# A two-layer decoder trunk: moved pooling, fold and norm sums, and first weights loaded as fp32 and rounded on the chip

### What is the reference?

```python
# D = 1024, sequence 2048, 2 layers, 256 memory tokens; per layer l:
h = rmsnorm(x, norm_mix_g[l])
proj = h @ w_in[l]                       # pooling a, q, k, v, forget gate, gating z, 3 gates
logf = log_sigmoid(f + b_forget[l])      # 8 heads of 64
y_a = pool_mixer(a, pool_w[l], pool_scale[l]) @ w_branch_a[l]
#     group g of 4: trailing mean over (2, 4, 8, 16) tokens minus the token,
#     a 64 x 64 map per group, a scale per channel
y_b = forgetting_attention(q, k, v, logf) @ w_branch_b[l]
y_c = spatial_gating(gelu(z)) @ w_branch_c[l]
merged = ga * y_a + gb * y_b + gc * y_c  # gates: sigmoid, per channel
x = x + merged @ w_out[l]
x = x + cross_attention(rmsnorm(x), rmsnorm(mem)) @ w_xo[l]    # 4 heads of 256
x = x + square(relu(rmsnorm(x) @ w_ff1[l])) @ w_ff2[l]         # d_ff = 4096
# at the end: rmsnorm(x, final_norm_g)
```

### What was edited?

- The q, k and v weights of layer 0's first two column blocks come as fp32 through SyncE's queue, between the tiles of x, into staging room (the four unused weight slots and the T tiles). VectorE rounds the first piece to bf16, GpSimd the other five. Other weight loads into those slots wait for the rounding.
- x is loaded in pieces of two chunks, except in tile 0, and the waits between its tiles are gone.
- In layer 0 the units of the first norms are woven at half their former spacing.
- Nine norms (QUADS) add their squares in fours: the pair sums stay fp32 in T tiles, VectorE adds two of them, and two matmuls by ones instead of four follow.
- The pooling difference comes one beat later, and the next pooling two beats later.
- The fold comes after the three gates (and the turn) of its block, not before the third; in that block the branches go in the order 1, 2, 0.
- The relu tiles of all four groups of the channel MLP use the Tf tiles, where groups 1 to 3 shared the T tiles with the norms.

```diff
+        self.staged = [s("staged%d" % i) for i in range(6)]
+        self.drounded, self.grounded = s("drounded"), s("grounded")
...
+    stage = [at("stage", [128, 8, 128], F32, a) for a in (WS + 12288, WS + 16384, WS + 20480, WS + 24576, TB, TB + 4096)]
...
+    for i in range(4):
+        t_free[i] = (s.grounded, 4 + i // 2)
...
-        norm_of[n] = (src, gcol, dst, ready, tw, pair, dst_free, 4 if pair else 8)
+        norm_of[n] = (src, gcol, dst, ready, tw, pair, dst_free, 8 if not pair else 2 if n in QUADS else 4)
...
-                Tr.take(("nsq", n, i), s.gsum if pair[i // 2] == "pool" else s.dsum, (n, i // 2))
+                if norm_of[n][7] == 2 and i % 2 == 0:
+                    Tr.take(("nsq", n, i), s.dsum, (n, "quad", i // 4))
+                else:
+                    Tr.take(("nsq", n, i), s.gsum if pair[i // 2] == "pool" else s.dsum, (n, i // 2))
...
+    def nsum(n, j):
+        Sqr.take((n, j), s.pnorm, (n, j))
+        step("nsum", n, j)
...
+        q, o, w = (0.8, 1, 3) if n[:2] == ("mix", 0) else (1.6, 2, 6)
+        if norm_of[n][7] == 2:
+            units = [(2.4, lambda: nsq(n, 0, 2)), (2.4, lambda: (nadd(n, 0, 1), nsq(n, 2, 4))), (2.4, lambda: nadd(n, 1, 2)),
+                     (2.4, lambda: (nsum(n, 0), nsq(n, 4, 6))), (2.4, lambda: (nadd(n, 2, 3), nsq(n, 6, 8))), (2.4, lambda: nadd(n, 3, 4)),
+                     (3, lambda: nsum(n, 1)), (8, lambda: nmm(n, 0, 2))]
+        elif norm_of[n][5]:
             units = [(3.4, lambda: nsq(n, 0, 2))] + [(3.4, lambda i=i: (nadd(n, i - 1, i), nsq(n, 2 * i, 2 * i + 2))) for i in (1, 2, 3)]
             units += [(3.4, lambda: nadd(n, 3, 4)), (4, lambda: nmm(n, 0, 4))]
         else:
-            units = [(1.6, lambda: nsq(n, 0, 2)), (1.6, lambda: nsq(n, 2, 4))]
-            units += [(1.6, lambda i=i: (nmm(n, i, i + 1), nsq(n, i + 4, i + 5) if i < 4 else None)) for i in range(8)]
+            units = [(q, lambda: nsq(n, 0, 2)), (q, lambda: nsq(n, 2, 4))]
+            units += [(q, lambda i=i: (nmm(n, i, i + 1), nsq(n, i + 4, i + 5) if i < 4 else None)) for i in range(8)]
 
         def mean():
             step("nrs", n)
             held.discard(bank["norm", n][0])
             ended[bank["norm", n][0]] = len(plan)
-        return units + [(0, mean)] + [(2 if dc else 6, lambda dc=dc: step("nout", n, dc)) for dc in range(8)]
+        return units + [(0, mean)] + [(o if dc else w, lambda dc=dc: step("nout", n, dc)) for dc in range(8)]
...
+    QUADS = [("xat", 0, 0), ("xat", 0, 1), ("xat", 1, 0), ("xat", 1, 1), ("mix", 1, 0), ("mix", 1, 1), ("mix", 1, 2), ("fin", 0, 0), ("fin", 1, 0)]
...
-            return [[("p1", l, fc, t, 0)], [("p1", l, fc, t, 1)]], [[], [("psum", l, fc, t)], [], [], [("pdiff", l, fc, t)]]
+            return [[("p1", l, fc, t, 0)], [("p1", l, fc, t, 1)]], [[], [("psum", l, fc, t)], [], [], [], [("pdiff", l, fc, t)]]
...
-                self.pooled = at + 3
+                self.pooled = at + 5
...
-            step("consts")
             run_with(qkv(l, 0, 0, low4) + forget(l, 0), sides(mix_norm(0, 1, fb)))
             step("init", l, 1)
             step("gvw", l)
             step("poolw", l)
             run_with(qkv(l, 1, 0, low4, "qk") + qkv(l, 0, 1, low4) + qkv(l, 1, 0, low4, "v") + forget(l, 1), sides(mix_norm(0, 2, fb)))
+            step("consts")
...
-                    if j % 2 == t == 0 and br == 2:
-                        take(every8, ("fold", l, j // 2), s.fold, (l, j // 2))
-                        step("fold", l, j // 2)
                     take(every8, ("gate",) + e, s.sig, e)
                     Txr.take(("gate",) + e, s.added if br == 1 else s.merged, (l, j, t))
                     step("gate", *e)
                 if j == t == 0:
                     take(every8, ("turn", l, 3, 3), s.ao, (l, 3, 3))
                     step("turn", l, 3, 3)
-                for br in range(3):
+                if j % 2 == t == 0:
+                    take(every8, ("fold", l, j // 2), s.fold, (l, j // 2))
+                    step("fold", l, j // 2)
+                for br in (1, 2, 0) if j % 2 == t == 0 else (0, 1, 2):
...
-            (Tfr if fg == 0 else Tr).take(("ff1",) + e, s.hid, e)
+            Tfr.take(("ff1",) + e, s.hid, e)
...
+    step("wf", 0)
+    steps(*[("round", i) for i in range(6)])
...
+    BY_DVE = (0,)
...
+                if kk == 2:
+                    e.wait_ge(s.dsum, (n, "quad", j))
...
+                if l == 0 and hc < 2:
+                    i6 = 3 * hc + "qkv".index(what)
+                    e.wait_ge(s.drounded if i6 in BY_DVE else s.grounded, i6)
+                else:
+                    e.wait_ge(s.w2nd[i] if hc % 2 else s.w[i], name)
...
+            if k == "round" and st[1] in BY_DVE:
+                i = st[1]
+                e.wait_ge(s.staged[i], 0)
+                copy(wsq[i % 3][:, i // 3, :, :], stage[i][:, :, :]).then_inc(s.drounded.sem, s.drounded.up(i))
...
+            elif k == "nsum":
+                n, j = st[1:]
+                tw, pair = norm_of[n][4:6]
+                out = sq[freed(Sqr.got[n, j])]
+                for half in range(2):
+                    e.wait_ge(s.gsum if pair[2 * j + half] == "pool" else s.dsum, (n, 2 * j + half))
+                tt(out=out[:, 0:tw], in0=Tg[Tr.got["nsq", n, 4 * j][0]][:, 0:tw], in1=Tg[Tr.got["nsq", n, 4 * j + 2][0]][:, 0:tw],
+                   op=ALU.add).then_inc(s.dsum.sem, s.dsum.up((n, "quad", j)))
...
-                e.wait_ge(s.gated, u + (1,))
+                for br in range(2):
+                    e.wait_ge(s.gated, u + (br,))
...
-            elif k == "load":
+            elif k == "round" and st[1] not in BY_DVE:
+                i = st[1]
+                e.wait_ge(s.staged[i], 0)
+                alone(s.grounded, i)
+                h.tensor_copy(out=wsq[i % 3][:, i // 3, :, :], in_=stage[i][:, :, :]).then_inc(s.grounded.sem, s.grounded.up(i))
+            elif k == "load" and st[1][:3] != ("qkv", 0, 0):
...
+                if free is None:
+                    e.wait_ge(s.drounded, BY_DVE[-1])
+                    e.wait_ge(s.grounded, 5)
...
-            elif k == "load2":
+            elif k == "load2" and st[1][1:3] != (0, 0):
...
-            for dc in range(8):
-                dma(out=xt[t][:, dc, :], in_=xT[dc, :, cols(t)]).then_inc(s.xin[t][dc].sem, s.xin[t][dc].up("first", 16))
+            n = 2 if t else 1
+            for dc in range(0, 8, n):
+                dma(out=xt[t][:, dc:dc + n, :], in_=xT[dc:dc + n, :, cols(t)].rearrange("d p c -> p d c")).then_inc(
+                    s.xin[t][dc].sem, s.xin[t][dc].up("first", 16))
+
+        def heads(hc):
+            for i in range(3 * hc, 3 * hc + 3):
+                dma(out=stage[i][:, :, :], in_=w_qkv[0, i % 3, hc].rearrange("p (kc n) -> p kc n", n=128)).then_inc(
+                    s.staged[i].sem, s.staged[i].up(0, 16))
 
         first(0)
         dma(out=vecs[:, :], in_=vecs_d).then_inc(s.vecs.sem, s.vecs.up(0, 16))
-        e.wait_ge(s.xin[0][6], "first")
+        heads(0)
         first(1)
+        heads(1)
+        first(2)
         dma(out=ctmp[:, :], in_=cst_d).then_inc(s.cst.sem, s.cst.up(0, 16))
-        e.wait_ge(s.xin[1][3], "first")
-        first(2)
-        e.wait_ge(s.xin[2][0], "first")
         first(3)
 
         def back(l, t):
-            for dc in range(8):
-                if l:
-                    e.wait_ge(s.xsave[t], l - 1)
-                dma(out=xt[t][:, dc, :], in_=(xs_t if l else xT)[dc, :, cols(t)]).then_inc(s.xin[t][dc].sem, s.xin[t][dc].up((l, "back"), 16))
+            n = 2 if t else 1
+            if l:
+                e.wait_ge(s.xsave[t], l - 1)
+            for dc in range(0, 8, n):
+                dma(out=xt[t][:, dc:dc + n, :], in_=(xs_t if l else xT)[dc:dc + n, :, cols(t)].rearrange("d p c -> p d c")).then_inc(
+                    s.xin[t][dc].sem, s.xin[t][dc].up((l, "back"), 16))
```

More of the change, by code:

```diff
@@ L117, in __init__ @@
         self.ginit, self.gsum, self.gpool = s("ginit"), s("gsum"), s("gpool")
-        self.xin = [[s("xin%d_%d" % (t, dc)) for dc in range(8)] for t in range(NTT)]
+        self.xin = [[s("xin0_%d" % dc) for dc in range(8)]]
+        for t in range(1, NTT):
+            halves = [s("xin%d_%d" % (t, i)) for i in range(4)]
+            self.xin.append([halves[dc // 2] for dc in range(8)])
         self.w = [s("w%d" % i) for i in range(NWS)]
+        self.staged = [s("staged%d" % i) for i in range(6)]
+        self.drounded, self.grounded = s("drounded"), s("grounded")
         self.w2nd = [s("w2nd%d" % i) for i in range(NWS)]
@@ L327, in begin_loads @@
             plan.append(("load", name))
-            if name[0] == "qkv" and name[3] == 1 and name[1:3] == (0, 0):
-                plan.append(("wf", 0))
             if name[0] == "qkv" and name[3] == 2:
@@ L376, in nadd @@
         for j in range(lo, hi):
-            Sqr.take((n, j), s.pnorm, (n, j))
+            if norm_of[n][7] == 4:
+                Sqr.take((n, j), s.pnorm, (n, j))
             step("nadd", n, j)
```

(37 more changed lines are left out.)

### What did one profiled run look like?

One profiled execution on the slowest core, in us unless ns is written; L12 is line 12 of the kernel. 1 busy time (PEld: TensorE's weight loads), 2 busy tenths in 40 slices (PEclk: granted clock), 3 DMA queues, 4 the chain that ended last, 5 costly groups with the idle time before them and its releaser, 6 DMA issues.

```text
span 2370.5 us, 39174 instructions; the slowest of 8 cores (2361.9 to 2370.5 us)
## 1 busy us (share of the span) xinstructions
PE 2271.5 (96%) x13730; PEld 1143.9 (48%) x13948; DVE 1190.9 (50%) x1881; ACT 926.6 (39%) x1414; POOL 280.0 (12%) x296
## 2 busy tenths in 40 slices
PE   6898999999999999999989989999999999999998
PEld 3575654445444444444445756444444444444444
DVE  5664454444456434343666455444445564344357
ACT  5685743324443111202337858332264430303024
POOL 3201200002000010000132021000020000100000
PEclk9999999999999999999999999999999999999998
DMA  8412453334600346221312306433262005732003
GB/s 197 70 20 29 55 134 36 36 36 81 98 1 1 45 58 76 36 37 49 107 51 30 47 11 73 119 43 48 42 108 35 1 1 63 89 39 34 1 19 125
DMA packets 168700, 129.07 MB, mean 54 GB/s; under 512 B 6272, under 2 KB 141568, under 8 KB 168512
## 3 DMA queue, kind: packets, MB, share of 16 engines
q0 software_dynamic: 139488, 81.05, 27.0%
q1 hardware_dynamic: 29024, 45.51, 6.0%
HBM read 190.14 MB, written 16.78 MB: 87 GB/s over the span
## 4 chain that ended last, share of the span: by engine, by line
PE 86%; DVE 4%; issue 3%; DMA 3%; ACT 2%; POOL 2%; DVEq 0%; SPq 0%; ACTq 0%; POOLq 0%
PE ps L1183 19%; PE ps L1171 18%; PE ps L1092 12%; PE ps L1111 5%; PE ps L1158 5%; PE ps L1003 4%; PE ps L1103 4%; PE ps L1139 3%; PE ps L973 3%; PE ps L1020 2%; PE ps L978 2%; DMA wsl<-w_branch_c 2%; PE ps L1083 1%; PE ps L1063 1%; PE ps L961 1%
## 5 line engine op out<-in xcount | busy, mean ns | idle before, releaser
L1171 PE MATMUL ps<-A,wsl 128*128 128x512 bf16 x1756 | 387.8, 379 | 1.9
L1092 PE MATMUL ps<-A,wsl 128*128 128x512 bf16 x1504 | 342.4, 380 | 2.1 <-issue 0.4
L1334 ACT ACTIVATE T<-ps 128x512 f32<-128x512 f32 x192 | 114.0, 596 | 581.9 <-PE ps L1171 574.0
L1183 PE MATMUL ps<-hid,wsl 128*128 128x512 bf16 x1506 | 330.9, 379 | 1.6
L1257 ACT ACTIVATE pb<-ps 128x1024 bf16<-128x1024 f32 (+1 forms) x320 | 278.1, 894 | 102.1 <-PE ps L1003 63.3
L1567 DVE TENSOR_TENSOR x<-ps,x 128x512 f32<-128x512 f32 (+2 forms) x272 | 178.6, 660 | 232.6 <-PE ps L1183 232.5
L1171 PEld LDWEIGHTS ps<-A,wsl 128*128 128x128 bf16 x1792 | 175.3, 98 | 211.2
L1183 PEld LDWEIGHTS ps<-hid,wsl 128*128 128x128 bf16 x1536 | 150.3, 98 | 181.2
L1092 PEld LDWEIGHTS ps<-A,wsl 128*128 128x128 bf16 x1536 | 150.1, 98 | 180.8 <-issue 1.9
L1561 DVE TENSOR_TENSOR hid<-T 128x512 bf16<-128x512 f32 x192 | 137.7, 719 | 198.2 <-ACT T L1334 198.2
L1528 DVE SCALAR_TENSOR_TENSOR T<-T,ps 128x512 f32<-128x512 f32 x128 | 85.0, 686 | 218.8 <-PE ps L1103 215.2
(11 more groups left out here) (155 smaller groups left out, 2712.1 us busy)
## 6 DMA issues: line engine op xcount, KB each, us to landing
wsl<-w_ff POOLq DMA_DIRECT2D x52, 512.0 KB, 5.9
x<-xT SPq DMA_DIRECT2D x64, 256.0 KB, 9.5
wsl<-w_in POOLq DMA_DIRECT2D x30, 512.0 KB, 9.4
wsl<-w_xkv POOLq DMA_DIRECT2D x16, 512.0 KB, 6.3
xsave<-x SPq DMA_DIRECT2D x32, 256.0 KB, 2.9
x<-xsave SPq DMA_DIRECT2D x32, 256.0 KB, 8.6
wsq<-w_qkv POOLq DMA_DIRECT2D x24, 256.0 KB, 6.1
wcr<-w_ff POOLq DMA_DIRECT2D x12, 512.0 KB, 10.5
```

Of the source, the lines that this page charges most:

```text
L1092: m = mm(ps[:, b, :], lhsT=w[:, dc, j % 2 * 128:j % 2 * 128 + 128], rhs=A[:, dc, cols(t)], start=dc == 0, stop=dc == 7)
L1171: m = mm(ps[:, b, :], lhsT=w[:, dc, jj * 128:jj * 128 + 128], rhs=A[:, dc, cols(t)], start=dc == 0, stop=dc == 7)
L1183: m = mm(ps[:, b, 0:tw], lhsT=w[:, kc, j % 2 * 128:j % 2 * 128 + 128], rhs=hid[:, kc, t * TT + c0:t * TT + c0 + tw], start=kc == 0, stop=k ...
```

### How long did it take before?

| | before |
|---|---|
| median of 3 runs | 2375.13 us (2373.65 to 2515.13) |
| the profiled execution | 2372.09 us, span of its slowest core 2370.5 us |
| TensorE busy with matmuls | 2271.5 us (96%) |
| VectorE, ScalarE, GpSimd busy | 1190.9, 926.6, 280.0 us |
| share of TensorE in the chain that ended last | 86% |
| 0 to 22.4 us: TensorE busy | 9.36 us |
| 22.4 to 85 us: TensorE busy | 56.26 us |

### Faster or slower?

New time over old: 0.9921, so faster.

| | before | after |
|---|---|---|
| median of the timed executions | 2376.37 us (11 runs) | 2361.4 us (11 runs) |
| ratio, 95% interval | | 0.9921 [0.9894, 0.9948] |
| span of the slowest core, profiled execution | 2370.5 us | 2357.5 us |
| span, median of the eight cores | 2366.8 us | 2341.1 us |
| TensorE busy | 2271.5 us (96%) | 2288.9 us (97%) |

The account below looks back on a forecast made before the run. TensorE was taken to bound the kernel, busy for 2271.5 of 2370.5 us. The terms 3 + 3.9 + 4 + 3 gave about 14 us, of which 11 came off 2375: 2364 us, 2352 to 2376 in 8 of 10 cases.

Parts of the forecast that it names:

- TensorE as the bound: Whole kernel: TensorE is busy for 2271.5 of 2370.5 us, so only its idle stretches and own instructions can be won.
- Late tails of VectorE and separate relu tiles: Pooling and relu tiles: of 15.9 us lost to VectorE's tails and 17.6 us to squares, 3 us should return.
- The start: First tiles of x and weights: without the wait before tile 1 it arrives a few microseconds sooner; 3 us gained.
- its 6 to 7 us: Start: estimated queue time for each 1.5 MB of fp32 weights, one ahead of tile 1, another ahead of tile 2.
- The feared dry stretch near 30 us: Slower case: second weight triple arrives behind tile 1, GpSimd rounds it piecewise, TensorE runs dry some 12 us; with delayed norms, 2385 us.
- The quads: Nine norms: 18 matmuls by ones fewer, at 0.215 us each, 3.9 us; VectorE's 18 extra additions are off the path.
- The fold one gate later: Fold in the gated merge: TensorE waited 6.0 us for its weights; one gate later, 4 us of that is gone.
- The six waits: Fold: TensorE stood 6.0 us in six waits for the fold's weights, of which 4 us were counted as gone.
- The 3 us held back because small waits tend to reappear: Whole kernel: of the sum of about 14 us only 11 were taken off 2375, as small waits tend to reappear elsewhere.
- The range: Whole kernel's time: 2352 to 2376 us in 8 of 10 cases, around a predicted 2364 us.
- the 14 us of the sum: Whole kernel: start 3, quads 3.9, fold 4, pooling and relu tiles 3, about 14 us.

Follow-up runs that it names:

- the spacing alone: The kernel before with only the next pooling two beats later, the pooling difference left where it was: 2360.7 us, 0.9948 [0.993, 0.9966].

### Why the first timing met the forecast, and why the change is worth twice as much

The main cause of the gain is the pooling of layer 0's and layer 1's attention stages, whose steps were moved apart and later in VectorE's order. These two numbers alone, put into the kernel before, made 2371.9 us into 2358.7 us (0.9945), and taken out of the changed kernel they left 0.9936 where the changed kernel, timed again, has 0.9886 (each against the kernel before of its own session): 12 to 13 us. Before, VectorE waited 3.36 us for GpSimd's window sums with attention's tail behind it, TensorE then waited 4.82 us for the tail, and its granted clock went down to 0.50 and stayed there for some 5 us after it had work again. The other edits together make the remaining 14 to 15 us.

- **The forecast began with TensorE as the bound, of which only idle stretches and its own instructions can be won: right but for the clock.** TensorE does set the time. But on core 0 the first attention stage lost 8.7 us, of which 2.8 us were idle time and 5.9 us were the same 2458 matmuls run at a higher clock. The clock was in no term of the forecast.
- **Late tails of VectorE and separate relu tiles, forecast at 3 us: the step that failed.** The mechanism was named (late tails of VectorE), the size was a quarter of what it is: 12 to 13 us from the pooling alone. Only part of the wait was counted, and the low clock behind it was not. The wait for this tail shrank from 4.82 to 1.24 us, and in the 6.8 us at 0.50 around its end TensorE was busy for 4.6 us, which at full clock would take 2.3 us less: 3.6 us and 2.3 us, an estimated 5.9 us on core 0. Layer 1 had the same wait of 4.82 us. Cores without other stretches of low clock gained 5.4 us in layer 0 and 5.9 us in layer 1. The medians gained 8.5 and 8.9 us, because most cores before had more stretches at 0.50, which did not all come back when the pooling was put back; what calls those stays open.
- **The start (the first weights and x asked for sooner), forecast at 3 us: right in its outcome.** The first attention score comes 2.3 us sooner (79.1 to 76.8 us), and the latest core 4 us sooner. In the five profiles with the new start it comes at 76.4 to 77.1 us (median of the cores), in the four with the old one at 78.6 to 81.2 us; its parts were not tried apart. The second tile of x was asked for 3.7 us sooner and squared 1.9 us sooner, with 1.5 MB of weights ahead of it. The forecast priced such a 1.5 MB from squares that it took to be through shortly after 10.44 us, when the last four of them ran until 13.05 us, so its 6 to 7 us is rather low. The feared dry stretch near 30 us, from weights that come late and are rounded one by one, didn't come: GpSimd's five roundings took 1.04 to 1.43 us each and the last ended at 32.66 us.
- **The quads (18 matmuls by ones fewer), forecast at 3.9 us: right.** With the nine norms back at four matmuls the four stages that hold them grew by 0.9, 0.9, 1.9 and 0.1 us, 3.8 us together.
- **The fold one gate later, forecast at 4 us: right for the slowest core alone.** The six waits, 6.0 us together, were core 0's, the slowest; four of the eight cores had no such wait in layer 0. In the kernels with the fold in its old place some core takes 224.0 to 227.9 us in the first gated merge, in those with the new place no core more than 222.4 us. Since the slowest core is the metric, the move counts. With the fold alone put back the time was 0.9898 of before instead of 0.9886, some 3 us, which lies within the two intervals. That faster attention leaves the fold's weights less time is argued, not shown: with the two pooling numbers alone three cores were late by 4 us or more, with the spacing alone none was.
- **The 3 us held back because small waits tend to reappear: not borne out.** No stage of the median core got longer.
- **The range held the first timing by luck, for a reason that was not in it.** In six of nine executions two to four cores ran at a lower clock. In the profiled one two cores had 0.81 from 1197 to 1358 us: they took 521.6 to 521.7 instead of 516 us for the stage in which it began and 242.6 instead of 229.6 us for layer 1's attention, and ended at 2357 us where the other cores ended at 2339 to 2346. Timed again in a later session the same kernel took 2346.71 us, below the range (2352 to 2376), and its gain of 26.8 us is about twice the 14 us of the sum.
- **Not tried apart:** the relu tiles. Waits of TensorE for VectorE's pair sums fell from 4.7 to 2.6 us on core 0, but the quads take such sums away too. The last stage's median stayed 2 us below before with the quads put back, but it fell by 1.8 us with the pooling alone as well, where the relu tiles are the old ones. What the separate tiles are worth is not shown.

### What carries over to other kernels?

When an engine that works in order waits for a second one, look at what stands behind it in its own program: a wait of 3.36 us on an engine busy half the time became 4.82 us of the bottleneck's. Price such a gap with the granted clock of the windows behind it, not by the wait alone: here the clock added an estimated 2.3 us to the 3.6 us of wait that could be won. But look where each low stretch stands before it is put down to the wait: the mean clock of the 32 us around this one, 0.84, took in another stretch that was not behind it. And read every core, in more than one session, before a stage's saving is called the kernel's: single cores of one and the same kernel differed by 5 us in one stage.

### What did the runs show of the hardware that was not expected?

**VectorE and GpSimd slowed each other down at the start.** While GpSimd rounded weights, some of VectorE's norm outputs took twice their time, and GpSimd's roundings took 1.30 to 1.43 us beside them and 1.04 us when VectorE was idle. Durations of the eight in 15 to 24 us (min/median/max ns), first before, then after, on core 0:

```profile
L1374 DVE SCALAR_TENSOR_TENSOR A<-x,vecs,rstd x8: 743/743/750, 15.2 to 19.9; 128x512 bf16<-128x512 f32 x8
```

```profile
L1418 DVE SCALAR_TENSOR_TENSOR A<-x,vecs,rstd x8: 737/742/1524, 15.8 to 22.0; 128x512 bf16<-128x512 f32 x8
```

The eight took 6.94 us instead of 5.39 us, in which GpSimd's first two roundings (2.74 us) fell; TensorE's first projection waited for them. Two of the eight took 1516 and 1524 ns, both begun while a rounding ran, and the other six 737 to 752 ns. The Trainium skill, page "SBUF — State Buffer", section "SBUF: two separate sides", says that a VectorE operation with two SBUF inputs and a GpSimd operation that reads SBUF lock each other out for a whole instruction. This trace agrees as far as it goes: each of these eight either kept some 742 ns or grew by up to 1524 - 742 = 782 ns, less than one rounding (1040 to 1432 ns).

**A granted clock between the two levels.** The 0.81 stood on two of a die's four cores for about 160 us while the other two ran at full clock, and on no core in the profiled executions of three later sessions, with the same kernel or with one part of it put back. The Trainium skill, page "TensorE: Matmul & The Clock Gate", section "Seeing it yourself", tells of a current limiter that takes a whole die to 13/16, which is 0.81, once three of its cores run dense matmuls. The figure agrees. That it takes the whole die doesn't agree with the profiled execution, where it stood on two cores, and in the later session all eight cores ran the same matmuls without it. Whether this limiter is what called the stretch is not shown.
